# A hybrid attention and recurrence block: 20 of 22 feed-forward gate and up pairs by seven block products instead of eight

### What does this kernel compute?

```python
def swiglu(h, w_in, w_out):
    gate, up = jnp.split(jnp.einsum('btd,df->btf', h, w_in), 2, axis=-1)
    return jnp.einsum('btf,fd->btd', jax.nn.silu(gate) * up, w_out)
...
        h = h + mix
        h = h + swiglu(rms_norm(h, ffn_norm[i]), w_ffn_in[i], w_ffn_out[i])
```

### Which lines change?

A gate and up pair is a product of a 1024 by 256 weight block with the normalised input. The change cuts it in two along the input rows, in two along the tokens, and in two as gate and up, and forms it by Strassen's scheme (in Winograd's form): seven products of a 512 by 128 weight block with half of the tokens, instead of eight. Each half span has 264 tokens in layer 0 and 256 in layer 1. `pair_product` is one of the seven: 4 row tiles by 3 matmuls.

Four of the seven weight blocks are sums of raw ones. POOL makes the first and the third (`first_sum`, `third_sum`), DVE the second and the fourth (`second_sum`, `fourth_sum`). The weight blocks are split in high and low after that, on ACT and DVE: a pair now splits 1024 + 2 x 1024 + 512 = 3584 columns (`high_up`, `high_sums` twice, `high_gate`, and `low_...` of the same) where it split 2048 before. On the input side four sums are made once a layer by POOL (`input_sum`), and seven splits of 1056 columns (1024 in layer 1) by ACT and DVE (`high_input`, `low_input`). The input must be normalised for this, which DVE does in 8 instructions (`normalize`).

Results are joined in PSUM. ACT copies a partial sum out three times a pair (`keep`), and DVE adds (`gate_late`, `up_late`, `up_early`), all in half spans. The first 2 of the 22 pairs stay as they were ("plain"). The other 20, q = 0 to 19, are joined in a pipeline: products three and four of pair q-1 stand behind products one and five of pair q. The last pair of a half has its products three and four inside the first output unit. The `psx` sums for the norm move ahead of the last row tile of the first gate unit. Loads of a pair go to two sets of buffers; the small weights of layer 0's successor are loaded after the last pair instead of at the start.

```diff
-MLP_UNITS = KT + 2 * (2 * FHALF + KT)
+PLAIN = 2
+FIRST_PAIRS = FHALF - PLAIN
+ALL_PAIRS = FT - PLAIN
+KQ = KT // 2
+MLP_UNITS = KT + 2 * PLAIN + 2 * KT
...
+    def first_sum(self, pool, q):
+
+        p, gate = self.b.sets[pair_set(q)], self.raw_gate(q)
+        self.wait_gate(pool, q)
+        self.wait_before(pool, self.s.five, q)
+        self.k.nc.gpsimd.tensor_tensor(p.s[:, 0:KQ], gate[:, 0:KQ], gate[:, KQ:KT], ALU.add).then_inc(self.s.sums.h, 1)
+
+    def third_sum(self, pool, q):
+
+        p = self.b.sets[pair_set(q)]
+        self.wait_up(pool, q)
+        self.wait_before(pool, self.s.seven, q)
+        self.k.nc.gpsimd.tensor_tensor(p.s[:, 2 * KQ:3 * KQ], self.raw_up(q)[:, 0:KQ], self.raw_gate(q)[:, 0:KQ], ALU.subtract)\
+            .then_inc(self.s.sums.h, 1)
...
+    def second_sum(self, dve, q):
+
+        p = self.b.sets[pair_set(q)]
+        self.wait_of(dve, self.s.sums, q, 2, 1)
+        self.wait_up(dve, q)
+        self.wait_before(dve, self.s.six, q)
+        self.k.nc.vector.tensor_tensor(p.s[:, KQ:2 * KQ], p.s[:, 0:KQ], self.raw_up(q)[:, 0:KQ], ALU.subtract)\
+            .then_inc(self.s.diff.h, 1)
+
+    def fourth_sum(self, dve, q):
+
+        p = self.b.sets[pair_set(q)]
+        self.wait_of(dve, self.s.diff, q, 2, 1)
+        self.wait_before(dve, self.s.three, q)
+        self.k.nc.vector.tensor_tensor(p.s[:, 3 * KQ:4 * KQ], self.raw_up(q)[:, KQ:KT], p.s[:, KQ:2 * KQ], ALU.subtract)\
+            .then_inc(self.s.diff.h, 1)
...
+        for m in range(KQ):
+            self.normalize(dve, m)
+        plain_gate(0)
+        self.lo(dve, self.plain_unit(1))
+        for m in range(KQ, KT):
+            self.normalize(dve, m)
+        plain_gated(0)
+        plain_up(0)
+        self.lo(dve, self.plain_unit(1) + 1)
+        self.low_up(dve, 0)
+        plain_product(0)
+        self.low_input(dve, 0)
+        plain_gate(1)
+        self.low_input(dve, 1)
+        plain_gated(1)
+        self.low_input(dve, 2)
+        self.second_sum(dve, 1)
+        plain_up(1)
+        self.low_input(dve, 3)
+        plain_product(1)
+        self.low_input(dve, 4)
+        self.low_up(dve, 1)
+        self.fourth_sum(dve, 1)
+        self.low_sums(dve, 1, 0)
+        self.low_input(dve, 5)
+        self.low_input(dve, 6)
+        self.up_early(dve, 0)
         for half in range(2):
-            for r in range(FHALF):
-                g, c = self.gate_unit(half, r), half * FHALF + r
-                self.wait_done(dve, g)
-                if c:
-
-                    dve.wait_ge(self.prod_r.h, c)
-                nc.vector.tensor_tensor(self.cols(b.gate), self.psum(0), self.cols(k.rstd), ALU.mult)\
-                    .then_inc(self.freed(g), 1)
-                self.lo(dve, g + 2)
-                dve.wait_ge(self.sg_r.h, c + 1)
-                nc.vector.tensor_tensor(b.gate[:, self.t0:T], b.gate[:, self.t0:T], b.sig[:, self.t0:T],
-                                        ALU.mult).then_inc(self.p_r.h, 1)
-                self.wait_done(dve, g + 1)
-                if c:
-
-                    dve.wait_ge(self.ml_r.h, c)
-                nc.vector.tensor_tensor(self.cols(b.up), self.psum(1), self.cols(k.rstd), ALU.mult)\
-                    .then_inc(self.freed(g + 1), 1)
-                if r < FHALF - 1:
-                    self.lo(dve, g + 3)
-                dve.wait_ge(self.p_r.h, c + 1)
-                self.wait_freed(dve, g + 1)
-                nc.vector.tensor_tensor(b.up[:, self.t0:T], b.up[:, self.t0:T], b.gate[:, self.t0:T],
-                                        ALU.mult).then_inc(self.prod_r.h, 1)
-                if r == FHALF - 1:
-                    dve.wait_ge(self.mh_r.h, c + 1)
-                    nc.vector.tensor_tensor(b.mid_lo[:, r, self.t0:T], b.up[:, self.t0:T],
-                                            b.mid_hi[:, r, self.t0:T].bitcast(F32), ALU.subtract).then_inc(self.ml_r.h, 1)
...
+            for q in range(*((1, FIRST_PAIRS), (FIRST_PAIRS, ALL_PAIRS))[half]):
+                begun, last = q == FIRST_PAIRS, q in (FIRST_PAIRS - 1, ALL_PAIRS - 1)
+                if not begun:
+                    self.gate_late(dve, q - 1)
+                    self.low_sums(dve, q, 1)
+                    self.gated_late(dve, q - 1)
+                    self.low_gate(dve, q)
+                if not last:
+                    self.second_sum(dve, q + 1)
+                if not begun:
+                    self.up_late(dve, q - 1)
+                if not last:
+                    self.fourth_sum(dve, q + 1)
+                    self.low_sums(dve, q + 1, 0)
+                if not begun:
+                    self.gated_early(dve, q - 1)
+                if not last:
+                    self.low_up(dve, q + 1)
+                if not begun:
+                    self.product_row(dve, q - 1)
+                if last:
+                    self.lo(dve, self.out_unit(half, 0))
+                self.up_early(dve, q)
...
+        self.hi(act, self.plain_unit(1))
+        self.high_input(act, 0)
+        plain_sigmoid(0)
+        self.hi(act, self.plain_unit(1) + 1)
+        self.high_input(act, 1)
+        self.high_input(act, 2)
+        self.middle_high(act, 0)
+        plain_sigmoid(1)
+        self.high_input(act, 3)
+        self.high_input(act, 4)
+        self.high_up(act, 1)
+        self.high_sums(act, 1, 0)
+        self.middle_high(act, 1)
+        self.keep(act, 0, 0)
+        self.high_input(act, 5)
+        self.high_input(act, 6)
+        self.high_sums(act, 1, 1)
+        self.keep(act, 0, 1)
+            for q in range(*((1, FIRST_PAIRS), (FIRST_PAIRS, ALL_PAIRS))[half]):
+                begun, last = q == FIRST_PAIRS, q in (FIRST_PAIRS - 1, ALL_PAIRS - 1)
+                if not begun:
+                    self.keep(act, q - 1, 2)
+                    self.sigmoid_late(act, q - 1)
+                self.keep(act, q, 0)
+                if not begun:
+                    self.high_gate(act, q)
+                if not last:
+                    self.high_up(act, q + 1)
+                    self.high_sums(act, q + 1, 0)
+                if not begun:
+                    self.sigmoid_early(act, q - 1)
+                if last:
+                    self.high_out(act, half, 0)
+                else:
+                    self.high_sums(act, q + 1, 1)
+                self.keep(act, q, 1)
+                if not begun:
+                    self.middle_high(act, q - 1 + PLAIN)
...
+        self.first_sum(pool, 0)
+        self.third_sum(pool, 0)
+        self.input_sum(pool, 0, b.ts[:, 0], b.xq[:, 1], b.xq[:, 0])
+        self.input_sum(pool, 1, b.ts[:, 1], b.xq[:, 3], b.ts[:, 0])
+        self.input_sum(pool, 2, b.ts[:, 3], b.xq[:, 2], b.ts[:, 1])
+        self.input_sum(pool, 3, b.ts[:, 2], b.xq[:, 3], b.xq[:, 1])
+        middle_low(0)
+        self.first_sum(pool, 1)
+        self.third_sum(pool, 1)
+        middle_low(1)
+        for q in range(1, ALL_PAIRS):
+            if q not in (FIRST_PAIRS - 1, ALL_PAIRS - 1):
+                self.first_sum(pool, q + 1)
+                self.third_sum(pool, q + 1)
+            if q == FIRST_PAIRS - 1:
+                middle_low(q - 1 + PLAIN)
+                self.first_sum(pool, q + 1)
+                self.third_sum(pool, q + 1)
+            elif q != FIRST_PAIRS:
+                middle_low(q - 1 + PLAIN)
...
+    def pair_product(self, pe, q, bank, weights, at, x, start):
+
+        p = self.b.sets[pair_set(q)]
+        w_hi, w_lo = weights
+        for t in range(KQ):
+            for n, (w, x_part) in enumerate(((w_hi, x[0]), (w_hi, x[1]), (w_lo, x[0]))):
+                done = self.k.nc.tensor.matmul(p.banks[bank], w[:, at + t, :], x_part[:, t, :], start=start and t == 0 and n == 0,
+                                               stop=t == KQ - 1 and n == 2, skip_group_check=True)
+        return done
+
...
+            for q in range(*((0, FIRST_PAIRS), (FIRST_PAIRS, ALL_PAIRS))[half]):
+                begun = q in (0, FIRST_PAIRS)
+                self.product_one(pe, q)
+                self.product_five(pe, q)
+                if not begun:
+                    self.product_three(pe, q - 1)
+                    self.product_four(pe, q - 1)
+                self.product_six(pe, q)
+                self.product_two(pe, q)
+                self.product_seven(pe, q)
...
+                            if c == 0 and t == 2:
+                                self.product_three(pe, q)
+                            elif c == 0 and t == 5:
+                                self.product_four(pe, q)
```

498 lines of the change are left out of this document (430 added, 68 removed).

### Where does the old version spend its time?

One profiled execution on the slowest core, in us unless ns is written; L12 is line 12 of the kernel. 1 busy time (PEld: TensorE's weight loads), 2 busy tenths in 40 slices (PEclk: granted clock), 3 DMA queues, 4 the chain that ended last, 5 costly groups with the idle time before them and its releaser, 6 DMA issues. The chain is left out here.

```text
span 1590.6 us, 33634 instructions
## 1 busy us (share of the span) xinstructions
PE 1530.2 (96%) x15009; PEld 1372.1 (86%) x15009; DVE 862.8 (54%) x1221; ACT 645.3 (41%) x896; POOL 163.6 (10%) x185
## 2 busy tenths in 40 slices
PE   7999998999999999998999999999889999999997
PEld 6988987999999999998998788888468888888886
DVE  5766765544432444587778655555765444344432
ACT  4654654332221222467588333333443232122222
POOL 3100100011100112400000410110010110001100
PEclk9999999999999999998999999999999999999999
DMA  4122122323332333563223100000323333233331
GB/s 136 55 60 74 55 66 54 105 81 93 103 92 78 88 93 108 151 181 134 81 66 91 54 3 4 4 5 4 108 59 93 100 93 110 76 93 94 104 104 56
DMA packets 226256, 127.62 MB, mean 80 GB/s; under 512 B 7960, under 2 KB 221104, under 8 KB 225856
## 3 DMA queue, kind: packets, MB, share of 16 engines
q1 hardware_dynamic: 225808, 125.39, 26.7%
q10 hardware_dynamic: 304, 0.08, 0.0%
HBM read 119.03 MB, written 6.42 MB: 79 GB/s over the span
## 5 line engine op out<-in xcount | busy, mean ns | idle before, releaser
L130 ACT ACTIVATE w_hi<-w_raw 128x1024 fp32r<-128x1024 f32 (+1 forms) x196 | 220.1, 1124 | 516.3 <-PE psg L790 307.4
L790 PE MATMUL psg<-x_hi,w_hi 128*128 128x264 f32 (+1 forms) x1080 | 350.9, 325 | 1.8 <-DVE w_lo L134 1.8
L790 PE MATMUL psg<-x_lo,w_hi 128*128 128x264 f32 (+1 forms) x1080 | 351.0, 325 | 0.0
L790 PE MATMUL psg<-x_hi,w_lo 128*128 128x264 f32 (+1 forms) x1080 | 350.2, 324 | 0.0
L134 DVE TENSOR_TENSOR w_lo<-w_raw,w_hi 128x1024 fp32r<-128x1024 f32 (+1 forms) x195 | 256.0, 1313 | 108.1 <-ACT w_hi L130 107.9
L790 PEld LDWEIGHTS psg<-x_hi,w_hi 128*128 128x128 f32 x1080 | 203.1, 188 | 20.2 <-DVE w_lo L134 2.2
L790 PEld LDWEIGHTS psg<-x_lo,w_hi 128*128 128x128 f32 x1080 | 203.2, 188 | 17.5 <-issue 0.2
L790 PEld LDWEIGHTS psg<-x_hi,w_lo 128*128 128x128 f32 x1080 | 203.7, 189 | 16.9
L1257 PE MATMUL psg<-mid_hi,w_hi 128*128 128x264 f32 (+1 forms) x528 | 170.8, 323 | 3.0 <-DVE w_lo L134 3.0
L1257 PE MATMUL psg<-mid_lo,w_hi 128*128 128x264 f32 (+1 forms) x528 | 170.0, 322 | 0.0
L1257 PE MATMUL psg<-mid_hi,w_lo 128*128 128x264 f32 (+1 forms) x528 | 169.4, 321 | 0.0
(11 more groups left out here) (423 smaller groups left out, 3069.3 us busy)
## 6 DMA issues: line engine op xcount, KB each, us to landing
w_raw<-in_w_ffn_in_dram SPq DMA_DIRECT2D x88, 512.0 KB, 3.8
w_raw<-in_w_ffn_out_dram SPq DMA_DIRECT2D x40, 704.0 KB, 4.5
w_raw<-in_w_qkv_dram SPq DMA_DIRECT2D x24, 512.0 KB, 3.7
w_raw<-in_w_rkv_dram SPq DMA_DIRECT2D x24, 512.0 KB, 3.7
w_raw<-in_w_o_attn_dram SPq DMA_DIRECT2D x8, 512.0 KB, 3.6
w_raw<-in_w_o_rwkv_dram SPq DMA_DIRECT2D x8, 512.0 KB, 4.0
v_first<-v_pair SPq DMA_DIRECT2D x8, 264.0 KB, 2.0
kk_in<-v_first SPq DMA_DIRECT2D x1, 2112.0 KB, 10.7
```

What stands on the lines that cost most here:

```text
L130: k.nc.scalar.activation(k.w_hi[j][:, 0:kt, :], k.raw[j][:, 0:kt, :], ACT.Copy).then_inc(k.hi_ready[j].h, 1)
L790: done = k.nc.tensor.matmul(k.psg[:, 2 * j + c, 0:size], w[:, t, :], x, start=t == first and n == 0, stop=t == last and n == 2)
```

### How fast was the old version?

| | us |
|---|---|
| median of 3 runs | 1594.73 |
| lowest and highest run | 1591.9, 1599.67 |
| span of the profiled execution | 1590.6 |
| PE busy | 1530.2 |
| DVE busy | 862.8 |
| ACT busy | 645.3 |
| POOL busy | 163.6 |

### What was expected?

PE bounds the kernel before; after the change, turns between DVE and POOL would. Halves of +8.6, -8.5, +13.0 and -3.4 us add +9.7 to the span of 1590.6, giving 1600.3; with 4.1 for the median, 1604.5, range 1584 to 1620.

### What happened to the run time?

The edit cost 0.54% of the run time.

| | us |
|---|---|
| median after, 11 runs | 1604.11 (1599.35 to 1611.41) |
| median before, 11 runs beside them | 1594.73 (1588.3 to 1599.67) |
| ratio after to before | 1.0054, 95% interval 1.0034 to 1.0075 |
| span of the profiled execution | 1603.2 (before 1590.6) |

What follows compares the result with a forecast made beforehand.

Steps and rivals of the forecast that it cites:

- The turn: Steady state of a pair: DVE and POOL taking turns make it 11.27 us in layer 0, 11.22 in layer 1.
- One of the signs named: In steady turns, POOL's sums would take near 1.7 to 2.4 us instead of 1.30.
- The price of 1.13 us for a POOL sum: A POOL sum between two DVE operations with two SBUF inputs costs DVE about 1.13 us.
- PE's own pace: A pair's 84 half-span matmuls take PE 10.24 us in layer 0, 9.9 in layer 1.
- The preparation: Start of each layer: `gate_late` of pair 0 starts 47.4 us (layer 0) and 46.3 (layer 1) after the first gate unit.
- The three late steps that the forecast names: Preparation: `w_lo` of third unit at 13.9 (PE wants 12.6), of fourth at 20.6 (19.8), `low_input` 0 at 28.1 (26.5).
- The sum: Four halves change by +8.6, -8.5, +13.0 and -3.4 us, together +9.7 on the span of 1590.6.
- (a): Rival, chance 0.08: DVE and POOL don't hinder each other, PE sets the turn, 53 us less work: 1542 to 1548.
- (b): Rival, chance 0.14: POOL's sums fall more often beside DVE's PSUM reads or waits, a turn of 10.7 us: 1588.
- (c): Rival, chance 0.16: late weight loads or `keep` lengthen the turn, cold clock in the preparation, 16 us more: 1620.

Runs made afterwards that it cites:

- e6b: Kernel after the change, with only the first weight sum moved from POOL to DVE: 1582.17 us, 0.992 of before.
- e1: Kernel after the change, with the first and third weight sums moved from POOL to DVE: 1565.91 us, 0.9823 of before.
- e3b: Kernel after the change, with POOL making the third weight sum twice into the same place: 1649.5 us in one run.
- e2b: Kernel after the change, with POOL's first and third weight sums each replaced by two fills with zeros that read nothing: 1578.44 us in one run.
- e7: Kernel after the change, with the first and third weight sums and four input sums on DVE, `mid_lo` left on POOL: 1565.14 us, 0.9807 of before.
- e4: Kernel after the change, with the four input sums of the preparation moved from POOL to DVE, weight sums left on POOL: 1595.71 us in one run.

### Why was the prediction right?

**The turn.** Forecast 11.27 and 11.22, measured 11.34 to 11.40 and 11.28 to 11.32, PE 92% and 90% busy in it. The order worked out from pairs of rows in another part of the kernel held step by step. From the end of `product_row`, forecast and measured end: `gate_late` 1.4 and 1.5, `low_sums` 3.15 and 3.2, the gated product 4.6 and 4.6, `low_gate` 6.3 and 6.3, the second sum 6.9 and 6.9, `low_sums` 9.25 and 9.3, `product_row` 11.3 and 11.4. The cause of the long turn is shown from three sides: fewer POOL reads (e6b, e1) shorten it, one more (e3b) lengthens it by 1.1, and writes in place of the sums' reads (e2b) leave it at PE's pace. One of the signs named didn't come: POOL's third sum takes 1.50 and not 1.7 or more, which is what the forecast's own order of steps had for it (4.3 to 5.75). The price of 1.13 us for a POOL sum is a little above the two numbers it was worked out from, 1.09 and 1.12, and these are what e3b bears out.

**PE's own pace.** Forecast 10.24 and 9.9 us a pair; e2b, where nothing holds PE, has 10.20 and 9.94. The 256-column matmul, for which no row existed, takes 118 ns as estimated.

**The preparation.** Forecast +47.4 and +46.3, measured +46.4 and +45.3. PE waits six times, 11.1 us in all. The three late steps that the forecast names are there, and a fourth that it doesn't, in the timeline of PE (the two waits left out are 0.62 and 0.81):

```profile
326.71 0.39 PE L790 MATMUL psg<-mid_hi_l,w_hi 128*128 128x264 f32 x1 [1.38 <-DVE w_lo L134]
333.45 0.39 PE L790 MATMUL psg<-mid_hi_l,w_hi 128*128 128x264 f32 x1 [0.62 <-DVE w_lo L134]
341.01 0.36 PE L1708 MATMUL psx<-x_quarters_hi_l,x_up_hi_l 128*128 128x264 f32 x1 [1.43 <-DVE x_quarters_lo_l L1317]
...
351.23 0.56 PE L1708 MATMUL psx<-t_hi_l,x_sums_hi_l 128*128 128x264 f32 x1 [6.23 <-ACT x_quarters_l L1112]
```

I had `w_lo` late by 1.3 and 0.8 and the input by 1.6. What I had put down to DVE for "nearly every product" is mostly one wait of 6.2 us for ACT's copy of the first product, which is queued behind the steps for pair 1.

**The sum.** By halves, forecast +8.6, -8.5, +13.0, -3.4; measured +6.8, -8.2, +11.2, -3.0. The term that was mis-sized is the first half of each layer, by 1.8 us twice: 1.0 in the preparation, and the first two turns, 9.99 and 10.74 us where I had 11.27 for each. In the first turn POOL has hardly anything left to read beside DVE: its first sum is done at 354.7 and its third at 360.1. The steady turns, 0.1 longer than forecast, took 0.5 of that back, and what follows them in a half about 0.5 more. The halves give +6.8 and the medians +9.4; the interval of the ratio reaches from 5.4 to 12.0 us, so the two agree. That the forecast median of 1604.5 lies within 0.4 us of the measured one is luck: against the forecast the halves are 2.9 us shorter, the stretches between, ahead and behind, put at no change, are 5.9 longer, and the median stands 0.9 above the span of the profiled execution where I had 4.1. The three errors cancel.

**The rivals.** (a) needed that POOL and DVE don't hinder each other: false. With most of the hindrance gone (`mid_lo` is still POOL's) the halves are 26 us (e1) and 34 us (e7) below before, of the 53 that this rival had; what it left out is mostly the preparation, where e7 is still 6.4 and 7.3 us behind the 34.5 and 32.6 that PE alone would take, and the turns of layer 1, 0.2 above PE's own. (b) needed a turn of 10.7: measured in the second turn of each half (10.7 to 10.95), not in the steady ones. (c) PE waited for no load of weights in the gate and up pairs, but the clock did fall in the preparation: 0.50 granted from 348.00 to 354.50, the 1.2 GHz level, while PE waited and behind it; PE had stood for 3 us before.

### What carries over to other kernels?

An idle GpSimd is no free helper for a busy VectorE when both read operands from SBUF: they take turns, and a sum of 512 columns that costs VectorE 0.6 us of its own costs it up to 1.1 on GpSimd. Before giving work away, count the VectorE operations with two SBUF inputs that it will stand between; work that only writes (e2b's fills), or that falls beside operations with an input in PSUM (L1276 in the kernel after, L1303 in e6b), cost it nothing here. After a change that takes work off the bound engine, work through one turn of all the engines in code order: here that gave the result to 0.1 us a turn. And cut the span at fixed places of the program: the halves told kernels apart by 1 us when the medians couldn't by 5.

### What I hadn't expected of the hardware

The stretch between the feed-forward parts has the same matmuls in every kernel here and takes 499.2 to 509.9 us. Its length goes with spells of half clock. Short ones of 3 to 7 us stand there in every execution; longer ones, of 10 to 17 us, come in some and not in others. Three stretches of 50 us, from the view of busy time in stretches, first from the kernel after, which has one long spell (between: 504.6):

```profile
1053.98:1103.98 50.00, 48.67 (x1387) 43.22 (x1383) 25.90 (x55) 13.87 (x23) 5.03 (x4) 0.86 0.02 4
```

and from e2b, which has two (509.9; in the first of these stretches a short one stands beside it):

```profile
891.46:941.46 50.00, 46.56 (x1000) 41.75 (x1002) 23.79 (x48) 15.59 (x25) 8.79 (x12) 0.86 0.09 24
...
1041.46:1091.46 50.00, 48.09 (x1385) 42.83 (x1384) 24.81 (x54) 15.49 (x27) 5.02 (x4) 0.86 0.01 4
```

0.86 over 50 us is 14 us at 1.2 GHz (0.14 x 50 / 0.5). Added up over the stretch, the traces have 17 us at half clock in the kernels before, e4 and e6b, which took 499.2 to 500.5; 24 to 34 us in those with 501.8 to 508.2; and 44 in e2b with 509.9. So each us more at half clock goes with about 0.4 us more of time, a long spell with about 5. Why a long one comes in one execution and not in another isn't settled; PE was busy 93 to 97% in these stretches.

The turns between DVE and POOL are strict in every steady turn that I read: whichever operation was issued first runs, the other engine's starts at its end, and the first engine's next one waits in its turn, as the three rows of POOL and the three long rows of DVE in the kernel after show.
